# An encoder trunk on eight cores: first-pass weights staged in SBUF as fp32 and cast on GpSimd

**Profile.** How to read it: one execution, slowest core, us unless ns; L and a number is a source line. 1 busy time by engine, 2 the same in 40 slices (tenths; PEclk the granted TensorE clock), 3 DMA queues, 4 the chain that set the end, 5 groups by cost and what they waited for, 6 DMA issues and landing times.

```text
span 7748.2 us, 78670 instructions; the slowest of 8 cores (7707.2 to 7748.2 us)
## 1 busy us (share of the span) xinstructions
PE 6396.3 (83%) x30955; PEld 3191.4 (41%) x31408; DVE 1276.1 (16%) x1877; ACT 1580.2 (20%) x2772; POOL 518.4 (7%) x443
## 2 busy tenths in 40 slices
PE   6777777777679988996799889967997799778877
PEld 3333333333434433443344334433443344457566
DVE  2200032000220032002210320022102200120210
ACT  3300023000240023012400240124011401130211
POOL 0000000000010011001100110011001100100100
PEclk8788877888879987998799879977998799889898
DMA  9799986999324432443254325532443244357466
GB/s 174 138 198 205 205 166 138 199 208 207 126 76 152 146 107 71 153 149 108 75 152 146 109 66 152 155 106 70 141 148 104 70 141 151 106 158 241 130 196 196
DMA packets 1064553, 1111.62 MB, mean 143 GB/s; under 512 B 14130, under 2 KB 1058610, under 8 KB 1059568
## 3 DMA queue, kind: packets, MB, share of 16 engines
q1 hardware_dynamic: 877440, 886.07, 36.8%
q0 software_dynamic: 186752, 220.49, 18.1%
HBM read 1085.99 MB, written 199.32 MB: 166 GB/s over the span
## 4 chain that ended last, share of the span: by engine, by line
PE 64%; DMA 22%; issue 5%; DVE 3%; ACT 3%; POOL 2%; DVEq 0%; POOLq 0%; ACTq 0%; SPq 0%
PE ps L273 63%; DMA ws<-w_gate 4%; DMA b_gate<-ws 4%; DMA ws<-w_down 3%; POOL xT L253 2%; DVE hn L256 2%; DMA b_down<-ws 2%; DMA ws<-w_up 2%; DMA ws<-w_in 2%; DMA ws<-b_up 1%; DMA ws<-b_down 1%; ACT hid L250 1%; PE ps L281 1%; DMA ws<-b_gate 1%; DVE bufA L253 1%
## 5 line engine op out<-in xcount | busy, mean ns | idle before, releaser
L273 PE MATMUL ps<-hn,ws 128*128 128x512 bf16 (+1 forms) x16687 | 3409.3, 365 | 576.2 <-DMA ws<-w_gate 194.2
L273 PEld LDWEIGHTS ps<-hn,ws 128*128 128x128 bf16 x16960 | 1683.5, 100 | 2302.6 <-issue 718.8
L273 PE MATMUL ps<-hid,ws 128*128 128x512 bf16 (+1 forms) x9600 | 1980.9, 366 | 190.3 <-DMA ws<-w_down 106.1
L273 PEld LDWEIGHTS ps<-hid,ws 128*128 128x128 bf16 x9760 | 969.9, 100 | 1180.2 <-issue 268.1
L250 ACT ACTIVATE sg<-ps 128x512 f32<-128x512 f32 (+1 forms) x440 | 244.0, 555 | 2667.2 <-PE ps L273 2666.9
L253 DVE TENSOR_TENSOR bufA<-bufA,rstd 128x512 f32<-128x512 f32 (+1 forms) x320 | 390.9, 1280 | 2203.0 <-ACT rstd L250 2203.0
L253 DVE TENSOR_TENSOR hid<-sg,ps 128x512 bf16<-128x512 f32 (+1 forms) x440 | 279.2, 635 | 2828.7 <-PE ps L273 2828.7
L253 POOL TENSOR_TENSOR xT<-xT,bufA 128x512 f32<-128x512 f32 (+1 forms) x256 | 367.1, 1469 | 4801.4 <-DVE bufA L253 4801.4
L273 PE MATMUL ps<-hid,onesm 128*128 128x512 bf16 (+1 forms) x468 | 205.4, 470 | 321.2 <-ACT hid L250 320.8
L250 ACT ACTIVATE hn<-ps 128x512 bf16<-128x512 f32 (+2 forms) x232 | 129.0, 568 | 1633.7 <-PE ps L273 1501.8
L250 ACT ACTIVATE hid<-ps 128x512 bf16<-128x512 f32 (+1 forms) x240 | 133.1, 555 | 699.8 <-PE ps L273 681.4
(11 more groups left out here) (67 smaller groups left out, 1426.8 us busy)
## 6 DMA issues: line engine op xcount, KB each, us to landing
ws<-b_gate SPq DMA_DIRECT2D x88, 2048.0 KB, 10.3
ws<-b_up SPq DMA_DIRECT2D x88, 2048.0 KB, 10.3
ws<-b_down SPq DMA_DIRECT2D x64, 2048.0 KB, 9.6
ws<-b_in SPq DMA_DIRECT2D x40, 2048.0 KB, 8.3
ws<-b_out SPq DMA_DIRECT2D x32, 2048.0 KB, 9.3
ws<-b_down SPq DMA_DIRECT2D x32, 1536.0 KB, 6.8
ws<-w_gate POOLq DMA_DIRECT2D x22, 2048.0 KB, 21.3
ws<-w_up POOLq DMA_DIRECT2D x22, 2048.0 KB, 26.3
```

The lines of the kernel that those rows point to most:

```text
L273: ins = e.matmul(out, lhsT=lt, rhs=rh, start=(sf and i == 0), stop=(sl and i == n - 1))
```

**Old kernel.**

| what | value |
|---|---|
| time, two runs | 7785.25 and 8463.41 us, median 8124.33 |
| the profiled execution's own time | 7750.83 us |
| its span (slowest core; all cores) | 7748.2 us (7707.2 to 7748.2) |
| TensorE busy | 6396.3 us, 83% |
| GpSimd busy | 518.4 us, 7% |
| granted clock of TensorE, by core | 0.877 to 0.880 |
| first store of the output (end of the first tile) | at 1991.6 us |
| HBM read, written | 1085.99 MB, 199.32 MB |

**Reference program.**

```python
def layer(x, ...):
    h = rmsnorm(x, g_mix_pre)
    z = h @ w_in                                   # 2048 x 2560: pool input u, q, k, v
    pool_out = pool_mix(u, ...)                    # trailing means, then 4 groups @ pool_w
    attn_out = attention(q, k, v, sinks)           # chunks of 64, window of 128
    mix = concat([pool_out, attn_out]) @ w_out     # 2048 x 2048
    x = x + rmsnorm(mix, g_mix_post)
    h = rmsnorm(x, g_ffn_pre)
    f = (silu(h @ w_gate) * (h @ w_up)) @ w_down   # 2048 x 5632, 5632 x 2048
    return x + rmsnorm(f, g_ffn_post)
```

**Change tried.** In the first tile, a panel no longer comes by one casting DMA. SyncE loads it in sub-blocks of 128 x 1024 fp32 (512 KB) into two staging buffers in turn, and GpSimd copies each into its part of the slot, which casts it to bf16: eight sub-blocks for a full panel, six for the short panels of `w_down`, two for `pool_w`. GpSimd then issues the write-back to the bf16 copy. A slot is tracked by eight keys in place of one. To make room, the two `t1` buffers of the attention become one. The later tiles load as before.

```diff
-    t1 = [sb(f"t1_{i}", [128, 256], F32) for i in range(2)]
+    t1 = [sb("t1_0", [128, 256], F32)] * 2
+    wstg = [sb(f"wstg{i}", [128, 1024], F32) for i in range(2)]
...
-    sem_wc = [sem("s_wc0"), sem("s_wc1")]
+    sem_ws = [sem("s_ws0"), sem("s_ws1")]
...
-    def W(s):
-        return ("W", s)
+    def WK(s):
+        return [("W", s, q) for q in range(8)]
...
+    stg_ctr = [0]
+
     def load_w(l, n, k0, nk, c0, dst_fn):
         s = next_slot()
         key = ("Wb", l, n, k0, c0)
+        dst = dst_fn(s)
         if cur["first"]:
-            J(st_gp, [], [W(s)], F_dma([(dst_fn(s), wview(w_src, l, n, k0, nk, c0))], sem_wc[s]), dma=(sem_wc[s], 1))
-            J(st_sp, [W(s)], [key], F_dma([(wview(w_bf, l, n, k0, nk, c0), dst_fn(s))], sem_wb[s]), dma=(sem_wb[s], 1))
+            nsub = 2 if n == "pw" else nk // 2
+            for q in range(nsub):
+                i = stg_ctr[0] % 2
+                stg_ctr[0] += 1
+                if n == "pw":
+                    src = w_src["pw"][l].rearrange("(j p) c -> p j c", p=128)[:, 4 * q:4 * q + 4, :]
+                    sview = wstg[i][:, :].rearrange("p (j c) -> p j c", j=4)
+                    dsub = dst[:, 4 * q:4 * q + 4, :]
+                else:
+                    src = w_src[n][l].rearrange("(kc p) c -> p kc c", p=128)[:, k0 + 2 * q:k0 + 2 * q + 2, c0:c0 + 512]
+                    sview = wstg[i][:, :].rearrange("p (j c) -> p j c", j=2)
+                    dsub = dst[:, 2 * q:2 * q + 2, :]
+                J(st_sp, [], [("wstg", i)], F_dma([(sview, src)], sem_ws[i]), dma=(sem_ws[i], 1))
+                J(st_gp, [("wstg", i)], [("W", s, q)], F_copy(dsub, sview))
+            J(st_gp, [("W", s, q) for q in range(nsub)], [key],
+              F_dma([(wview(w_bf, l, n, k0, nk, c0), dst)], sem_wb[s]), dma=(sem_wb[s], 1))
         else:
-            J(st_sp, [key], [W(s)], F_dma([(dst_fn(s), wview(w_bf, l, n, k0, nk, c0))], sem_w[s]), dma=(sem_w[s], 1))
+            J(st_sp, [key], WK(s), F_dma([(dst, wview(w_bf, l, n, k0, nk, c0))], sem_w[s]), dma=(sem_w[s], 1))
...
-            J(st_act, [PS(bo)], [("t1", j % 2)], F_act(ta[64:128, 0:256], ps[64:128, bo, 0:256], AF.Ln))
-            J(st_act, [("t1", j % 2)], [("t2", j % 2)], F_act(tb_[0:64, 0:256], ta[64:128, 0:256], AF.Exp, scale=-1.0))
+            J(st_act, [PS(bo)], ["t1"], F_act(ta[64:128, 0:256], ps[64:128, bo, 0:256], AF.Ln))
+            J(st_act, ["t1"], [("t2", j % 2)], F_act(tb_[0:64, 0:256], ta[64:128, 0:256], AF.Exp, scale=-1.0))
```

**Estimate beforehand.** The prediction took the two-buffer staging ring to bound the first tile: 21.6 us of turns plus 1.1 of write-back issue, 22.7 us a panel against 21.0, about +150 us over 86 panels; from 7785 it forecast 7940 us, range 7480 to 8400.

**Outcome.** The edit cost 6.5% of the run time.

The changed kernel is 6.5% slower: the ratio of its times to those of the kernel before is 1.0645, with a 95% interval of 1.0589 to 1.0702. Over all executions the medians are 8958.02 us (11 runs, 8250.33 to 9120.4) and 8422.56 us (10 runs, 7767.44 to 8616.68). The profiled execution of the changed kernel spans 8265.1 us.

A forecast was written before the change was run, and what follows sets the result against it.

The forecast's parts named there:

- The change acts in the first tile alone, and there loads bind: First token tile, about 2000 us: only there are the DMA engines full, so only there does the change act.
- The ring's turn is the new limit, with load and cast one after the other: Staging ring, first tile: two 512 KB buffers turn in 5.4 us each; eight sub-blocks take 21.6 us a panel.
- A load alone lands in 3.0 us, and beside the write-back in 3.6: Staging loads: 512 KB takes 3.0 us alone, about 3.6 beside the write-back, worked out from store times.
- The write-back slows a load by 0.6 us and adds 1.1 us of issue, 3.5 us a panel: First-tile write-back: loads take 3.6 us beside it against 3.0 alone; its issue on GpSimd adds up to 1.1 us.
- A cast takes 1.6 us: GpSimd copy of 1024 columns in the ring: about 1.6 us, estimated from a two-input 128x512 addition of 1.47 us.
- The side: Whole kernel: slower, 7940 us from 7785; chances 0.47 slower, 0.25 within 2%, 0.28 faster.
- Without the cast the engines need 16 us a panel and no longer bind: DMA engines, first tile: 9.4 us for 4 MB of fp32, 16 us with the write-back, so they stop binding.
- the rival that promised 7430 us: First tile: better overlap, cast near 1 us, loads 3.0 us; 17 us a panel saves 4 us each. Chance of faster: 0.28.
- A slower cast would be the danger: GpSimd cast in the ring: at 2.9 us a panel would take 27 to 28 us, adding 570 us.
- 86 panels: First tile: some 86 full panels, each +1.7 us, about +150 us in all.

**Why the prediction had the side right and the size wrong.**

**Main cause.** The measured loss is that of a staging ring too shallow for the traffic it shares the DMA engines with. A panel's fp32 goes through two 512 KB buffers, so at most 1 MB is in flight, and each buffer must wait for its load to land (5.3 us on the mean), for the 1.04 us cast and for some 0.25 us around them before the next load starts: four turns of 6.6 us. The panel period in the gate and up stage of the first tile rose from 20.4 to 26.5 us (means of the eight cores), while the DMA engines fell from full to about 0.73. With six such buffers for those panels, and bytes, casts and write-back as they were, the period was 20.3 us again, the engines were full, and the kernel took 7990.52 us in place of 8250.33.

**The step that failed** is the landing time of a load in the ring. The forecast took 3.0 us for 512 KB alone and 3.6 us beside the write-back, worked out from the landing of stores that had the DMA engines to themselves. The runs showed 4.4 us with only a sixteenth of the write-back left, and 5.3 us with all of it. In the forecast's own terms, a panel of the changed kernel was 22.7 us: four turns of 3.6 (load), 1.6 (cast) and 0.2 us (semaphores), and 1.1 us for issuing the write-back. Measured, it was four turns of 5.34, 1.04 and 0.24 us. The load adds 7.0 us a panel to the forecast, the cast takes 2.2 off, and the 1.1 for the issue goes too: the 0.24 us are the same with all of the write-back and with a sixteenth, so it passes while loads are awaited. Together that makes 26.5, within 0.1.

- *The change acts in the first tile alone, and there loads bind.* Right. The first output store moved by 479 us on core 6, and the remaining 5741 us did not move by 1 us.
- *The ring's turn is the new limit, with load and cast one after the other.* Right: a kernel that differs only in doing every cast twice has panels longer by 3.6 us with two buffers.
- *A load alone lands in 3.0 us, and beside the write-back in 3.6.* This is the error. The fastest in the trace took 3.3 us, but with a second load in flight, and nearly no write-back, the mean was 4.4. The median 2 KB packet of these loads took 84 ns and the mean one 103, or 114 with a sixteenth of the write-back; why some are so much slower, with eight cores loading at once, was not isolated. The Trainium skill, page "DMA: Bandwidth & Descriptors", section "Anatomy of one DMA", fits 2.0 us plus bytes at 436 GB/s for one DMA that GpSimd issues, which makes 3.2 us for 512 KB, an estimate. These loads are SyncE's; the smallest landing agrees with it and the median of 4.8 us over all stages does not.
- *The write-back slows a load by 0.6 us and adds 1.1 us of issue, 3.5 us a panel.* Right in size, by another split. Leaving out fifteen sixteenths of it saved 3.8 us a panel, and nearly all of that is the 0.9 us that a load lands sooner. Loads issued right behind it landed after 9.9 and 6.8 us. With the write-back in four pieces a panel took 26.1 us, so it is mostly its volume beside a shallow ring, not its moment.
- *A cast takes 1.6 us.* Mis-sized: 1.04 us. The Trainium skill, page "GPSIMD Engine Reference", section "Elementwise — side-by-side cycle accounting", gives 1.03 cycles per element where a loop has little to compute. With the 1.2 GHz of its example that makes 0.88 us for 1024 columns, an estimate; the trace has 1.04 us for 1024 and 0.62 us for 512, so 0.82 ns a column and about 0.2 us to start, and the rate agrees.
- *The side.* It was right in part by luck. With the cast at its measured 1.04 us and all else as forecast, a panel would have come to 20.5 us, under the 21.0 taken for the kernel before, and the forecast would have come out a little faster, by some 45 us. The cast, too dear, stood in for a part of the load's missing time.
- *Without the cast the engines need 16 us a panel and no longer bind.* They do not bind with two buffers, but the size is wrong: the packets of a panel add up to 19.4 us (13.2 for the load, forecast 9.4; 6.2 for the write-back, forecast 6.7), and with six buffers, which fill the engines, a panel took 20.3 us. The 9.4 us came from stores that ran alone with rows of 8 KB, while weight rows are 2 KB; which of the two counts was not isolated. This error also carried the rival that promised 7430 us: it had the cast right, near 1 us, but panels of 17 us were not reached by any ring that was run, and full engines took 20.3 us a panel, only 0.1 us less than in the kernel before.
- *A slower cast would be the danger.* Right in mechanism: doubled casts cost 280 us in all with two buffers. With six buffers for the gate and up panels they added nothing that shows there (20.4 us for 20.3), though GpSimd was busy for 82% of the time. GpSimd's speed is a term of the turn and not the limit.
- *86 panels.* Right, with 78 full and 8 short ones: 6.0 us by 86 is 520 us, against 501 us by which the first tile grew on the mean of the cores.

TensorE's granted clock fell in the first tile (0.84 on core 6 before, 0.77 on core 2 after, over its length), in which it waited 754 us for weights in place of 385. It is idle between panels in both kernels, and what a panel costs there is set by when its weights arrive, so a slower matmul mostly takes from the wait. That is argued; no run isolated it.

**What to carry to other kernels.**

When one DMA is replaced by a load, an engine's pass and a reuse of the buffer, work out the bytes in flight over the turn's time and set them beside what the engines can move; a ring that doesn't fill them gives away what the removed work had cost. Take the landing time from loads that run in the same company: here a load took 3.3 us at best, 4.4 us with one other in flight, and 5.3 us with the write-back as well. And before staging at all, price the engines' work after the change from transfers as like it as can be had, in row length and in what runs beside them: here a panel took 20.3 us with full engines, against 20.4 before, so a ring that fills them had nothing to win.

**What was not expected of the hardware.**

- The landing time hardly fell with the size: 512 KB took 4.6 us and 256 KB 4.0 us (medians), the latter with up to four in flight.
- Taking the cast out of the DMA saved little of the engines' time: 14.9 us a panel for the casting load, 13.2 us for the plain one, which reads the same fp32 rows.
- A GpSimd cast of 128x1024 fp32 took 1.04 us, a two-input addition of 128x512 1.66 us: a third of the time per column.
- With the later tiles loading one 128 KB block sixteen times in place of a whole 2 MB panel, these loads became slower, though bytes and row length were the same: 18.0 us to landing for `b_down` on core 6 (17.4 on core 2, whose row is shown), against 8.7 in the changed kernel and 9.6 before on core 6. From the first store of `yp` to that of `ys` core 6 took 6215 us in place of 5741. That the repeated addresses are the cause is likely and was not tested by itself.

```profile
ws<-b_down SPq DMA_DIRECT2D x64, 2048.0 KB, 17.4
```
